# A decoder layer on one core: gate sums, waits and low parts in other places, and block products that alternate between two column halves

### What is the reference?

```python
def decoder_layer(x, ...):
    h = rmsnorm(x, g_mix_norm)
    z = h @ w_in                                   # (1024, 2304)
    ...                                            # attention, short convolution
    x = x + mixed @ w_o
    hm = rmsnorm(x, g_mlp_norm)
    x = x + jnp.square(jax.nn.relu(hm @ w_up)) @ w_down        # 1024 -> 4096 -> 1024
    gate = jax.nn.sigmoid(rmsnorm(x, g_ple_norm) @ w_ple_gate) # 1024 -> 1024
    x = x + gate * (p @ w_ple)
    return x, new_k, new_v, new_conv
```

### What does the change do?

On TensorE the order inside a pair of block products becomes: for each weight part, both column halves, so the two banks alternate with every product; one wait for the low parts of both halves stands ahead of the pair. In the gate, the wait for the low parts of x is put at each of the first products instead of ahead of the unit, and the sums of squares come behind units 1 and 4 instead of 0 and 1. VectorE makes the low parts `2 * PAIRS + j` after the block products instead of within the last step, and takes and finishes the gate's units one after the other. ScalarE squares two tiles before the first root instead of after it.

```diff
+X2_LO_AT = {at_: n for n, at_ in enumerate(X2_ORDER)}
+ONES_BEHIND = (1, 4)
...
             for k in range(3 * PAIRS, 4 * PAIRS):
                 hi_of_x2(k)
+                if k >= 3 * PAIRS + 2:
+                    square2(k - 2)
             root2_of(0)
-            for k in range(3 * PAIRS, 4 * PAIRS):
-                square2(k)
+            square2(4 * PAIRS - 2)
+            square2(4 * PAIRS - 1)
             root2_of(1)
...
                 if ph == LAST_DOWN and s == P3:
                     lo_of_x2(PAIRS + j)
-                    lo_of_x2(2 * PAIRS + j)
...
-            for k in range(3 * PAIRS, 4 * PAIRS):
+            for k in range(2 * PAIRS, 4 * PAIRS):
                 lo_of_x2(k)
             dve.wait_ge(x2_summed, PAIRS)
             dve.wait_ge(s4_landed, 16 * PHASES)
             invert_x2(0)
-            take_gate(0)
-            take_gate(1)
-            invert_x2(1)
-            for f in range(2, len(UNITS) + 2):
-                finish(f - 2)
-                if f < len(UNITS):
-                    take_gate(f)
+            for f in range(len(UNITS)):
+                if f == 2:
+                    invert_x2(1)
+                take_gate(f)
                 for n in range(2, KT):
                     if f == last_unit(n - 2):
                         lo_of_w(nth(PHASES, 0, 0) + 2 * n)
                         lo_of_w(nth(PHASES, 0, 0) + 2 * n + 1)
+                finish(f)
...
-                for c in range(2):
-                    if j == 0:
-                        pe.wait_ge(t_lo_ready, 2 * g + c + 1)
-                    for k in range(HK):
-                        for p, (w, x) in enumerate(((wr_hi, t_hi), (wr_hi, t_lo), (wr_lo, t_hi))):
+                if j == 0:
+                    pe.wait_ge(t_lo_ready, 2 * g + 2)
+                for k in range(HK):
+                    for p, (w, x) in enumerate(((wr_hi, t_hi), (wr_hi, t_lo), (wr_lo, t_hi))):
+                        for c in range(2):
                             ins_ = pe.matmul(banks[:, 2 * j + c, 0:QC], w[q % W_RING][:, k, :],
...
-                if n == 0:
-                    pe.wait_ge(x2_lo, 3 * PAIRS - 1 if c == 0 else 4 * PAIRS)
...
                 for k in range(KT):
+                    if n == 0 and c < 2:
+                        pe.wait_ge(x2_lo, X2_LO_AT[k, c] + 1)
...
-                if f < 2:
-                    ones_of_half(f)
+                if f in ONES_BEHIND:
+                    ones_of_half(ONES_BEHIND.index(f))
```

### What does the profiler show before the change?

One profiled execution on the slowest core, in us unless ns is written; L12 is line 12 of the kernel. 1 busy time (PEld: TensorE's weight loads), 2 busy tenths in 40 slices (PEclk: granted clock), 3 DMA queues, 4 the chain that ended last, 5 costly groups with the idle time before them and its releaser, 6 DMA issues.

```text
span 1242.5 us, 22335 instructions
## 1 busy us (share of the span) xinstructions
PE 1202.0 (97%) x9022; PEld 1190.4 (96%) x9022; DVE 881.9 (71%) x1353; ACT 602.9 (49%) x1035; POOL 184.2 (15%) x229
## 2 busy tenths in 40 slices
PE   5999999999999999999999999999999999997997
PEld 5999999899999999999999999999999999996997
DVE  6666577677484477988656897658976579997765
ACT  5566455465543257545445434564444744463211
POOL 3322234141042210000010000000000001033000
PEclk9999999899999999999999999999999999998999
DMA  8611010011136636562466533655536455424223
GB/s 207 170 54 55 18 39 20 25 32 38 37 88 153 187 106 176 188 154 35 136 140 186 161 61 102 154 138 163 128 76 162 122 156 137 86 82 174 42 47 53
DMA packets 120770, 133.28 MB, mean 107 GB/s; under 512 B 39442, under 2 KB 86190, under 8 KB 118608
## 3 DMA queue, kind: packets, MB, share of 16 engines
q1 hardware_dynamic: 108576, 96.33, 25.5%
q0 software_dynamic: 11344, 35.48, 15.6%
q10 hardware_dynamic: 752, 0.09, 0.1%
HBM read 101.87 MB, written 14.19 MB: 93 GB/s over the span
## 4 chain that ended last, share of the span: by engine, by line
PE 74%; DVE 5%; issue 1%; POOL 1%; ACT 0%; POOLq 0%; DVEq 0%; ACTq 0%
PE banks L2485 49%; PE banks L2177 14%; PE banks L2502 7%; PE banks L2192 1%; PE banks L2317 1%; DVE wr_lo L1949 1%; DVE xg_lo L1938 1%; DVE t_lo L1960 1%; POOL sq_sum L1130 0%; PE banks L2267 0%; DVE prob L1744 0%; PE banks L2466 0%; DVE xt L2052 0%; PE banks L2236 0%; DVE xt L2046 0%
## 5 line engine op out<-in xcount | busy, mean ns | idle before, releaser
L2485 PE MATMUL banks<-t_hi,wr_lo 128*128 128x264 f32 x1792 | 508.7, 284 | 0.0
L2485 PE MATMUL banks<-t_hi,wr_hi 128*128 128x264 f32 x1792 | 506.3, 283 | 1.5 <-DVE t_lo L1960 1.5
L2485 PE MATMUL banks<-t_lo,wr_hi 128*128 128x264 f32 x1792 | 505.6, 282 | 0.0
L2485 PEld LDWEIGHTS banks<-t_hi,wr_hi 128*128 128x128 f32 x1792 | 336.4, 188 | 1.8 <-DVE t_lo L1960 1.7
L2485 PEld LDWEIGHTS banks<-t_lo,wr_hi 128*128 128x128 f32 x1792 | 336.5, 188 | 0.0
L2485 PEld LDWEIGHTS banks<-t_hi,wr_lo 128*128 128x128 f32 x1792 | 335.8, 187 | 0.0
L1458 ACT ACTIVATE wr_hi<-raw 128x512 fp32r<-128x512 f32 x208 | 130.1, 629 | 262.7 <-PE banks L2485 246.3
L2177 PE MATMUL banks<-act_hi,w_hi 128*128 128x352 f32 x624 | 208.7, 334 | 0.6 <-DVE act_lo L1636 0.6
L2177 PE MATMUL banks<-act_hi,w_lo 128*128 128x352 f32 x624 | 202.3, 324 | 0.0
L2177 PE MATMUL banks<-act_lo,w_hi 128*128 128x352 f32 x624 | 202.0, 324 | 0.0
L1949 DVE TENSOR_TENSOR wr_lo<-raw,wr_hi 128x512 fp32r<-128x512 f32 x208 | 144.7, 699 | 41.8 <-ACT wr_hi L1458 41.0
(11 more groups left out here) (244 smaller groups left out, 1785.2 us busy)
## 6 DMA issues: line engine op xcount, KB each, us to landing
raw<-in_w_up SPq DMA_DIRECT2D x16, 1024.0 KB, 6.8
raw<-in_w_down SPq DMA_DIRECT2D x16, 1024.0 KB, 6.0
t_raw<-t_kept SPq DMA_DIRECT2D x24, 528.0 KB, 5.6
w_st<-in_w_in SPq DMA_DIRECT2D x18, 512.0 KB, 4.0
raw<-in_w_up POOLq DMA_DIRECT2D x8, 1024.0 KB, 8.9
s<-raw POOLq DMA_DIRECT2D x8, 1024.0 KB, 7.7
raw<-s POOLq DMA_DIRECT2D x8, 1024.0 KB, 8.1
raw<-in_w_down POOLq DMA_DIRECT2D x8, 1024.0 KB, 8.6
```

What stands on the lines that cost most here:

```text
L2485: ins_ = pe.matmul(banks[:, 2 * j + c, 0:QC], w[q % W_RING][:, k, :], piece(x, g, c)[:, k, :], start=(fresh and k == 0 and p == 0), stop=( ...
```

### How fast was the old version?

| | before |
|---|---|
| median of three runs | 1240.02 us |
| the profiled execution's own time | 1244.58 us |
| its span in the trace | 1242.5 us |
| TensorE busy | 1202.0 us (97%) |
| VectorE busy | 881.9 us (71%) |
| ScalarE busy | 602.9 us (49%) |
| GpSimd busy | 184.2 us (15%) |
| block products (L2485) in the chain that ended last | 49% |
| gate products (L2502) in the same chain | 7% |

### Did it help?

Run time went up by 0.70%.

The kernel became slower: 1248.59 us median of five runs (1247.46 to 1251.73) against 1241.37 us for the kernel before in the same comparison, a ratio of 1.0070 with a 95% interval of 1.0054 to 1.0085.

| | after |
|---|---|
| the profiled execution's own time | 1251.73 us |
| its span in the trace | 1249.6 us |
| TensorE busy | 1204.1 us (96%) |
| VectorE busy | 882.6 us (71%) |
| ScalarE busy | 603.1 us (48%) |

What follows compares the result with a forecast made beforehand. The prediction took TensorE to bound the kernel where the change acts. Its terms, +1.5 +1 +1 -1 and a little for low parts beside GpSimd, were summed to +4 us, giving 1244 us, range 1227 to 1270.

Steps and rivals of the forecast that it cites:

- the merged wait: Block products, last step: the first half's 12 products now come after the second half's low-part wait, costing 1.45 us.
- the gate: After the block products: waits of 3.79 and 5.24 us become one of some 14 us; unit 7 starts near 1167, before 1166.
- where the bank changes now, the intervals are no shorter than the others, so I expect the rate to stay: Block products: alternating the halves leaves the product rate unchanged, at 121 ns each.
- 5 ns for each bank change: Block products, alternative case: each bank change costs some 5 ns and the kernel ends near 1270 us.
- a chain of about 17 us: Gate: root, table, sigmoids, finish, three units, reciprocal, take and weight parts between second sum and unit 7, 17 us.
- the shorter tail: End of the kernel: a shorter tail gives back 1 us.
- +1.5, +1, +1 and -1: Whole kernel: the sum's numbered terms, among them +1.5 for the merged wait and -1 for the tail.
- a little for low parts beside GpSimd: Low parts made beside GpSimd operations: a small unnumbered addition within the +4 us sum.

### Why the prediction had the direction right and the size too small

**The main cause is the order of the block products, which the prediction put at nothing.** It forecast 4 us more; the same comparison gave 7.2 us more in the medians (1241.37 to 1248.59 us), and the traces 7.1 us. Alternating the two column halves makes a pair (24 products into two PSUM banks, one for each half) take 2926.7 ns in place of 2906.7, measured over 84 pairs without a wait (245.84 against 244.16 us). With 224 pairs that is 224 x 20.0 ns = 4.5 us. With alternation in three of every four pairs only, the same stretch took 245.42 us, three quarters of the difference, and the kernel took 1243.55 us against 1240.93. With the rest of the change in place and the halves in turn again, it took 244.16 us. "Slower" was right for reasons that the prediction named, the merged wait and the gate, but they make 3.0 of the 7.2 us.

**The step that failed: "where the bank changes now, the intervals are no shorter than the others, so I expect the rate to stay."** Two places of the order were read as the price of a bank change, and read on one side only: in the kernel before, the intervals at the two bank changes are the longest of all, 127.5 ns against a mean of 121.1, which spoke against a gain but not for a rate that stays. Nor are they a price for each change, since with a change at every product the mean is only 121.9 ns. In the kernel before each of the 24 places of a pair has its own interval, from 116.7 to 127.5 ns, the same within about 1 ns in all 84 pairs; under the new order other places have other intervals (115.8 to 129.2 ns). What repeats so exactly in these two kernels is set by the program's order, not by what other engines do at the moment. The prediction did name the risk, as 5 ns for each bank change, but that wasn't it either: with alternating banks and another order of weights a pair took 2915.5 ns on average, and with the banks in turn and no weight repeated 2933.3 ns, the slowest of all. Neither the number of bank changes nor that of repeated weights orders the four numbers, and a price for each of both doesn't either: with the banks in turn 8 repeats go with 26.6 ns less, with alternating banks 12 repeats go with 11.2 ns more. What in the order sets the interval stays open. The Trainium skill, "TensorE: Matmul & The Clock Gate", section "Back-to-back issue gap", gives N / 2.4 + 2.5 ns as the isolated gap of a warm product, which would be 112.5 ns for 264 columns (an estimate by that formula), and says that in a stream of weight loads and products both set the spacing. These traces show such a stream, with a mean of 121.1 ns before and 121.9 after, so the formula for the isolated gap gives neither.

**The merged wait: the right kind, in another place.** In each step the second half's low part used to be waited for behind the first half's 12 products, and is now waited for ahead of the pair. The prediction took the one wait that the trace shows, 1.53 us in the last step, and added those 12 products, 1.45 us. (It counted two waits; the trace has the same one at the product and at its weight load.) Counted from the starts, with the 0.07 to 0.11 us by which the second product behind a wait comes late, the waits within the block products rose from 1.9 to 4.4 us, 2.5 us more. But the last step's wait rose only from 1.53 to 1.74 us, and that although its low part took 2.36 us in place of 1.25 beside a GpSimd operation: TensorE came to this pair 6.4 us later than before, and VectorE's low part was done 3.1 us behind it before and 1.8 us behind it now. The rest is three new waits, of 1.16, 0.36 and 0.23 us as the profile counts them. Where the longest stands, at 498.76 us, the kernel before shows no wait: there the low part of the second half was done at 499.00 and its first product started at 499.06, just as the first half's 12 products ended, a margin of zero. With the halves in turn behind the one merged wait all four waits are there, 4.8 us by the same count, so they belong to the merged wait and not to the order. Where the prediction put 1.45 us, 0.2 were measured; that the merged wait cost time all the same, through three steps that the prediction had not looked at, is in part luck.

**The gate: right in its steps.** The prediction traced a chain of about 17 us from the second sum of squares to the weights of unit 7, the seventh of the gate's 24 units, and expected a wait of some 14 us, with unit 7 about 1 us later than it was. In the trace the second sum's root starts at 1155.11 us and unit 7 at 1172.71, 17.6 us, after a wait of 13.77 us. From the last block product to unit 7 it is 38.8 us, and it was 38.9 us before. TensorE then ran at a granted clock of 0.5 (1.2 GHz) for part of this unit, which took 5.6 us in place of 3.8, and the shorter tail gave 1.1 us back. From the last block product to the end: 115.2 us before, 115.7 after; 0.5 us more, where the prediction had 1. With the block products left as they were and only the gate's part changed, the kernel took 1242.47 us against 1240.93, a ratio whose interval includes 1. So the waits of 3.79 us for the low part of a weight and of 5.24 us for the sums of squares, 9 us together, became one of 14 us that ends at the same distance from the block products, and nothing was won. The longer waiting cost nothing there because TensorE's work in that stretch went faster, 25.0 us busy in place of 29.9: before, the granted clock was half from 1132.6 to 1136.0 and from 1146.2 to 1153.0 us; now it stayed full until the long wait.

**The prediction's sum.** The terms that it names, +1.5, +1, +1 and -1, make 2.5 us, and the rest of its 4 is "a little for low parts beside GpSimd". The nearest to that in the traces is the low part of the last step, 1.1 us longer, which is within that step's wait already.

**The parts don't add.** The change's block loop in the kernel before cost 0.26% (0.11 to 0.40) and the gate's part alone 0.12% (-0.04 to 0.27), both together 0.70% (0.54 to 0.85); the gap is little more than the intervals allow, and the traces show where it lies. With the old gate, TensorE's first gate product waits for VectorE's lag; when the block products end later, that wait shrinks, from 3.79 to 1.8 us. The new gate has no such wait left to give back: in the three kernels that have it, with block stretches of 652.8, 655.8 and 659.9 us, it takes 115.7 to 116.3 us from the last block product to the end, so nearly all that is lost in the block products reaches the end. Of the rest of that difference, 1.5 us lie in when the clock fell in the one execution traced.

Sum of the change, from the traces: order +4.5, merged wait +2.5, gate +0.5, earlier start of the block products -0.3; 7.2 us, where the spans as printed differ by 7.1.

### What carries over to other kernels?

In a long stretch where TensorE never waits, measure the time of a whole repeated group between two like products far apart, and treat every reordering of it as a change of rate to be tried: 20 ns in 2,907 are invisible in one interval and 4.5 us in the sum. Before merging two waits into one, look for places where the second operand came just in time, since the profile shows no wait there. And a wait that is removed matters only if the engine's next wait doesn't end at the same moment: follow the chain to the next operand that the engine needs.

### What did the runs show of the hardware?

The same 24 products of 264 columns, with the same operands, took 2906.7, 2915.5, 2926.7 or 2933.3 ns a pair in four orders. In three of them each of the 84 pairs measured took the same within 1 ns. In the fourth the 2915.5 ns are the mean of a cycle of three pairs, of about 2940, 2909 and 2897 ns, all with the same order, so a product's interval depends on more than its place in the pair. The kernel that alternates in three pairs of four shows that the pair before matters: its pair in turn took 2909.9 ns in place of 2906.7, and the alternating ones behind it 2923.5, 2926.5 and 2926.8. The trace shows a weight load for each product whatever stands before it (1,792 for each of the three kinds), so a weight that follows itself is loaded again.
